# Half of a mixture product moved into an earlier stage, and the retrieval's first gathers and routing rearranged

## The diff under test

In the chunk preparation, 16 units are added (eight token tiles times two halves of 512 columns): PE multiplies the attention half by its half of `w_out` (four matmuls) and adds the scaled residual (one matmul with a scaled identity), ACT copies the sum out of PSUM, SP stores it in HBM (`partial`) and reads the operands. In the retrieval stage the mixture product has four matmuls a half instead of eight; DVE adds the stored partial sum. The first head is routed between the products, all products come ahead of the remaining norms, the norms of tiles 2 and 3 and the routing of heads 2 to 7 are in the first tile's loop, and the gathers of the first head are issued as their slots come free: two as soon as the head is chosen, four after the last product, two after tiles 4 to 7 have been set down.

```diff
-def prepare_chunks(nc, ps, feat, mixT, consts, low_rank, params, chunks, gates):
-    ones = consts["ones"]
+def prepare_chunks(nc, ps, feat, mixT, consts, low_rank, params, chunks, gates, attended, x, w_out, partial):
+    ident, ones = consts["ident"], consts["ones"]
+    UNITS = 2 * TT
+    EACH = UNITS // HP
...
+        w = feat[:, 14 * SEQ:16 * SEQ].rearrange("p (k c) -> p k c", c=HALF)
+        at_b, x_b, sum_b = ([sb(f"{n}{b}", [P, HALF]) for b in range(2)] for n in ("at_b", "x_b", "sum_b"))
...
+            def load_w(n):
+                sp.dma_start(w, w_out[:, 0:4, n * HALF:(n + 1) * HALF]).then_inc(w_in, 16)
+
+            def load_unit(u):
+                i, n = u % TT, u // TT
+                if u >= 2:
+                    sp.wait_ge(united, seen(u - 1))
+                sp.dma_start(at_b[u % 2][:].rearrange("p (k t) -> p k t", t=P), attended[:, :, i * P:(i + 1) * P]
+                             ).then_inc(unit_in[u % 2], 16)
+                sp.dma_start(x_b[u % 2][:], x[i * P:(i + 1) * P, n * HALF:(n + 1) * HALF]).then_inc(unit_in[u % 2], 16)
+
+            def store_unit(u):
+                i, n = u % TT, u // TT
+                sp.wait_ge(aside, seen(u + 1))
+                sp.dma_start(partial[i * P:(i + 1) * P, n * HALF:(n + 1) * HALF], sum_b[u % 2][:]
+                             ).then_inc(set_by[u % 2], 16)
             for hp in range(2):
                 sp.dma_start(lr[hp][:], low_rank[hp]).then_inc(lr_in[hp], 16)
+            load_w(0)
+            for u in range(2):
+                load_unit(u)
...
+                    for u in range(EACH * hp + 2 * d, EACH * hp + 2 * d + 2):
+                        if u + 2 == TT:
+                            sp.wait_ge(united, seen(TT))
+                            load_w(1)
+                        if u + 2 < UNITS:
+                            load_unit(u + 2)
+                        store_unit(u)
             for d in range(2):
...
+                    if x < 2:
+                        after(pe, aside, EACH * (hp - 1) - 2 + 2 * x)
...
+            def unit(u):
+                bank = u % EACH
+                if u == 0 or u == TT:
+                    pe.wait_ge(w_in, seen(16 * (u // TT) + 16))
+                pe.wait_ge(unit_in[u % 2], seen(32 * (u // 2) + 32))
+                pe.wait_ge(sigs, seen(4 * min(u // EACH + 2, HP)))
+                after(pe, aside, u - EACH + 1)
+                into = ps[:, bank * HALF:(bank + 1) * HALF]
+                pe.matmul(into, scaled[:], x_b[u % 2][:], start=True, stop=False)
+                for k in range(4):
+                    last = pe.matmul(into, at_b[u % 2][:, k * P:(k + 1) * P], w[:, k, :], start=False, stop=(k == 3))
+                last.then_inc(united, 1)
             low_ranks(0)
             norms(0)
             out_gate(0)
+            pe.wait_ge(scaled_made, seen(1))
             for hp in range(HP):
                 if hp + 1 < HP:
                     low_ranks(hp + 1)
                     norms(hp + 1)
+                for u in range(EACH * hp, EACH * hp + 2):
+                    unit(u)
                 bonus(hp)
                 if hp + 1 < HP:
                     out_gate(hp + 1)
+                for u in range(EACH * hp + 2, EACH * hp + 4):
+                    unit(u)
...
+            def set_aside(hp, part):
+                for u in range(EACH * hp + 2 * part, EACH * hp + 2 * part + 2):
+                    act.wait_ge(united, seen(u + 1))
+                    after(act, set_by[u % 2], 16 * (u // 2))
+                    act.copy(sum_b[u % 2][:], ps[:, u % EACH * HALF:(u % EACH + 1) * HALF]).then_inc(aside, 1)
+            act.mul(scaled[:], ident[:], ALPHA).then_inc(scaled_made, 1)
             act.wait_ge(written, seen(1))
             front(0)
             root(0)
             for hp in range(HP):
                 decays(hp, 0)
+                if hp:
+                    set_aside(hp - 1, 1)
                 if hp + 1 < HP:
                     front(hp + 1)
                 decays(hp, 1)
+                set_aside(hp, 0)
                 if hp + 1 < HP:
                     root(hp + 1)
                 keep_gate(hp)
+            set_aside(HP - 1, 1)
...
+        w = more[:, 0:2, :].rearrange("p s c -> p (s c)").rearrange("p (k c) -> p k c", c=D)
+        spare = more[:, 2:4, :].rearrange("p s c -> p (s c)").rearrange("p (i c) -> p i c", c=D)
...
-        stage_in = [ahead] + [xt[(i - 1) % 3] for i in range(1, TT)]
-        (const_made, mix_in, w_in, ky_in, ln1_in, centred, squared, var_made, logged, rooted, finished, fin_links,
+        stage_in = [ahead[:]] + [t_[:] for t_ in xt] + [spare[:, i, :] for i in range(4)]
...
-        SUMS = ((7, 6),) + ((0, 1),) * (TT - 1)
-        routes = {(0, 0): (0, PH - 2), (0, 1): (0, PH - 1), (1, 0): (1, 0), (1, 1): (1, 1), (2, 0): (1, 2)}
-        choices = {(0, 0): (0, PH - 3), (0, 1): (0, PH - 2), (1, 0): (0, PH - 1), (1, 1): (1, 0), (2, 0): (1, 1),
-                   (2, 1): (1, 2)}
+        SUMS = (7, 6) + (0, 1, 7) * 4 + (0, 1)
+        routes = {(0, 1): (0, 3), (1, 0): (0, 4), (1, 1): (0, 5), (2, 0): (0, 6), (2, 1): (0, 7)}
+        routes.update({(3 + n // 2, n % 2): (1, n) for n in range(PH)})
+        choices = {(0, 0): (0, 2)}
+        choices.update({divmod(2 + n, 2): (0, 3 + n) for n in range(PH - 3)})
+        choices.update({divmod(7 + n, 2): (1, n) for n in range(PH)})
...
+        BATCHES = ((0, 2), (2, 5), (5, PH))
...
+            def fetch(i, e, first):
+                pool.wait_ge(chosen, seen(PH * i + e + 1))
+                for b in range(2):
+                    n = 2 * (PH * i + e) + b
+
+                    pool.sem_inc(apart, 1)
+                    pool.tensor_copy(picks[b][:], idx[:, ds(i * NSEL + (2 * e + b) * SLOTS, SLOTS)]
+                                     ).then_inc(picked, 1)
+                    pool.wait_ge(picked, seen(n + 1))
+                    for j in range(SLOTS):
+                        pool.wait_ge(spent[j], seen(n))
+                        if first and b == 0 and j == 2:
+                            pool.wait_ge(product, seen(2 * TT))
+                        if first and b == 0 and j == 6:
+                            for m in range(4, TT):
+                                pool.wait_ge(set_down[m], seen(16))
+                        pool.sem_inc(apart, 1)
+                        pool.indirect_dma_start(
+                            out=slot[j], out_offset=None, in_=uv,
+                            in_offset=bass.IndirectOffsetOnAxis(ap=picks[b][:, j:j + 1], axis=0),
+                        ).then_inc(landed[j], 16)
+            fetch(0, 0, True)
+            with pool.Fori(1, PH) as e:
+                fetch(0, e, False)
+            with pool.Fori(1, TT) as i:
                 with pool.Fori(0, PH) as e:
-                    pool.wait_ge(chosen, seen(PH * i + e + 1))
-                    for b in range(2):
-                        n = 2 * (PH * i + e) + b
-
-                        pool.sem_inc(apart, 1)
-                        pool.tensor_copy(picks[b][:], idx[:, ds(i * NSEL + (2 * e + b) * SLOTS, SLOTS)]
-                                         ).then_inc(picked, 1)
-                        pool.wait_ge(picked, seen(n + 1))
-                        for j in range(SLOTS):
-                            pool.wait_ge(spent[j], seen(n))
-                            pool.sem_inc(apart, 1)
-                            pool.indirect_dma_start(
-                                out=slot[j], out_offset=None, in_=uv,
-                                in_offset=bass.IndirectOffsetOnAxis(ap=picks[b][:, j:j + 1], axis=0),
-                            ).then_inc(landed[j], 16)
+                    fetch(i, e, False)
...
-            sp.dma_start(mixT[:, 0:4, :], attended).then_inc(mix_in, 16)
-            sp.dma_start(w, w_out).then_inc(w_in, 16)
-            for i in range(4):
-                sp.dma_start(stage_in[i][:], x[i * P:(i + 1) * P, :]).then_inc(x_in[i], 16)
+            sp.dma_start(stage_in[0], partial[0:P, :]).then_inc(x_in[0], 16)
+            sp.dma_start(w, w_out[:, 4:8, :]).then_inc(w_in, 16)
+            for i in range(1, TT):
+                sp.dma_start(stage_in[i], partial[i * P:(i + 1) * P, :]).then_inc(x_in[i], 16)
...
+            for n, i in enumerate(ORDER):
+                if i:
+                    sp.wait_ge(mix_normed, seen(n + 1))
+                    sp.dma_start(hidden[i * P:(i + 1) * P, :], stage_in[i]).then_inc(set_down[i], 16)
...
             def mix_half(i, n):
-                if i == 1:
+                h = 2 * i + n
+                if h == 2:
                     pe.wait_ge(finished, seen(3))
-                elif i:
-                    pe.wait_ge(mixed, seen(2 * i - 1 + n))
-                for k in range(KT):
-                    last = pe.matmul(ps[:, SUMS[i][n] * HALF:(SUMS[i][n] + 1) * HALF], mixT[:, k, i * P:(i + 1) * P],
-                                     w[:, k, n * HALF:(n + 1) * HALF], start=(k == 0), stop=(k == KT - 1))
```

(131 more changed lines are left out.)

30 lines of the change are left out of this document (10 added, 20 removed).

## The computation

```python
mix = jnp.concatenate([y_attn, y_rwkv], -1) @ w_out[l]        # both halves 512 wide
h = layer_norm(DEEPNORM_ALPHA * h + mix, ln1_g[l], ln1_b[l])
f = peer_ffn(h, peer_wq[l], peer_keys[l], peer_u[l], peer_v[l])
h = layer_norm(DEEPNORM_ALPHA * h + f, ln2_g[l], ln2_b[l])

def peer_ffn(h, wq, keys, u, v):            # 8 heads, 16 experts each out of 128*128
    q = (ht @ wq).reshape(t, 8, 2, 128)
    sc = einsum('thpc,hpnc->thpn', q, keys)
    s1, i1 = top_k(sc[:, :, 0], 16); s2, i2 = top_k(sc[:, :, 1], 16)
    cs, ci = top_k(all 256 sums of s1 and s2, 16)
    idx = i1[ci // 16] * 128 + i2[ci % 16]; gate = softmax(cs)
    # by chunks of 128 tokens
    z = einsum('cd,ced->ce', hc, u[ic]); y = einsum('ce,ced->cd', gc * gelu(z), v[ic])
```

## The kernel as it stood

| | before |
|---|---|
| median of three runs | 4376.7 us |
| the profiled execution's own time / its span | 4375.28 us / 4373.5 us |
| granted TensorE clock, mean | 0.938 |
| busy, of the span | PE 81%, DVE 58%, ACT 29%, POOL 32% |
| gathered (software queue) | 1073.81 MB, 59.4% of 16 engines' span |
| one half of a mixture product (L1306) | 7.03 us |
| last mixture product ends / first gather issued | about 1679 us / 1680.59 us |
| chunk preparation 540 to 680 us, mean granted clock by 20 us | 0.51 to 0.83 |

### Its profile

One profiled execution on the slowest core, in us unless ns is written; L12 is line 12 of the kernel. 1 busy time (PEld: TensorE's weight loads), 2 busy tenths in 40 slices (PEclk: granted clock), 3 DMA queues, 4 the chain that ended last, 5 costly groups with the idle time before them and its releaser, 6 DMA issues.

```text
span 4373.5 us, 49486 instructions
## 1 busy us (share of the span) xinstructions
PE 3535.8 (81%) x13404; PEld 2045.5 (47%) x13404; DVE 2540.5 (58%) x5442; ACT 1281.5 (29%) x3619; POOL 1415.1 (32%) x1238
## 2 busy tenths in 40 slices
PE   8986644999999898887887887887887887887776
PEld 3434413999999744443333333333333333333322
DVE  2215483444444258866666676676666666667444
ACT  0003461233223222322333333333333333333222
POOL 0000001000000002454554554554554554554553
PEclk9987766999999799999999999999999999999999
DMA  2110043111111146998998999998999999999997
GB/s 78 38 44 10 16 150 101 35 43 41 34 35 32 53 169 250 417 421 356 421 421 367 422 421 370 422 421 366 421 422 376 415 421 390 403 421 408 407 421 328
DMA packets 266999, 1179.55 MB, mean 270 GB/s; under 512 B 88896, under 2 KB 126400, under 8 KB 134080
## 3 DMA queue, kind: packets, MB, share of 16 engines
q0 software_dynamic: 147456, 1073.81, 59.4%
q1 hardware_dynamic: 119488, 105.08, 7.4%
HBM read 1147.87 MB, written 30.93 MB: 270 GB/s over the span
## 4 chain that ended last, share of the span: by engine, by line
DVE 20%; DMA 17%; PE 14%; issue 10%; ACT 2%; POOL 2%; DVEq 1%; ACTq 0%; POOLq 0%; SPq 0%
DMA mixT<-in_uv,ex_picks 12%; PE ps L1372 8%; DVE ex_more L1626 5%; DMA ex_more<-in_uv,ex_picks 5%; DVE mixT L1626 3%; PE ps L1326 3%; PE ps L1306 2%; POOL mixT L1235 1%; DVE ex_hot L1604 1%; DVE ex_hot L1601 1%; DVE ex_row L1606 1%; DVE ex_sc L1564 1%; DVE ex_i L1570 1%; DMA ex_ahead<-hidden 1%; DVE ex_at L1570 1%
## 5 line engine op out<-in xcount | busy, mean ns | idle before, releaser
L1372 PE MATMUL ps<-mixT,ex_diag 128*128 128x512 f32 x2048 | 943.6, 604 | 220.3 <-ACT ex_diag L1468 220.3
L1372 PE MATMUL ps<-ex_more,ex_diag 128*128 128x512 f32 x2048 | 938.0, 601 | 210.6 <-ACT ex_diag L1468 210.5
L1235 POOL DMA_INDIRECT mixT<-in_uv,ex_picks x512 | 674.5, 1317 | 752.5 <-PE ps L1372 658.6
L1626 DVE CUSTOM_DVE_ANT_0 mixT<-mixT,ex_hc 128x1024 f32<-128x1024 f32 x512 | 617.2, 1224 | 399.5 <-DMA mixT<-in_uv,ex_picks 373.7
L1626 DVE CUSTOM_DVE_ANT_0 ex_more<-ex_more,ex_hc 128x1024 f32<-128x1024 f32 x512 | 616.8, 1225 | 332.6 <-DMA ex_more<-in_uv,ex_picks 310.7
L1235 POOL DMA_INDIRECT ex_more<-in_uv,ex_picks x512 | 620.1, 1211 | 554.6 <-PE ps L1372 432.5
L1372 PEld LDWEIGHTS ps<-mixT,ex_diag 128*128 128x128 f32 x2048 | 376.4, 191 | 727.7 <-issue 373.9
L1372 PEld LDWEIGHTS ps<-ex_more,ex_diag 128*128 128x128 f32 x2048 | 369.3, 190 | 695.9 <-issue 369.2
L1460 ACT ACTIVATE ex_act_z<-ex_z 128x2 f32<-128x2 f32 x512 | 104.1, 203 | 1416.3 <-DVE ex_z L1626 1416.1
L1468 ACT ACTIVATE ex_diag<-ident,ex_wt 128x128 f32<-128x128 f32 x1024 | 346.9, 386 | 0.0
L169 PE MATMUL ps<-xT,pr_w 128*128 128x512 f32 x640 | 277.1, 596 | 18.0 <-DMA pr_w<-in_w_tiles 18.0
(11 more groups left out here) (282 smaller groups left out, 3767.5 us busy)
## 6 DMA issues: line engine op xcount, KB each, us to landing
chunks<-pc_st SPq DMA_DIRECT2D x16, 1280.0 KB, 6.5
rc_dia<-chunks SPq DMA_DIRECT2D x256, 64.0 KB, 2.5
rc_stk<-chunks SPq DMA_DIRECT2D x32, 384.0 KB, 3.7
pr_w<-in_w_tiles SPq DMA_DIRECT2D x20, 512.0 KB, 3.3
feat<-in_wq SPq DMA_DIRECT2D x8, 1024.0 KB, 11.9
mixT<-in_uv,ex_picks POOLq DMA_INDIRECT x512, 11.7
ex_more<-in_uv,ex_picks POOLq DMA_INDIRECT x512, 12.1
xT<-in_x_t SPq DMA_DIRECT2D x2, 2048.0 KB, 9.5
```

The lines of the kernel that those rows point to most:

```text
L1235: pool.indirect_dma_start(out=slot[j], out_offset=None, in_=uv, in_offset=bass.IndirectOffsetOnAxis(ap=picks[b][:, j:j + 1], axis=0),).the ...
L1372: last = pe.matmul(ps[:, m * HALF:(m + 1) * HALF], diag[:, j, :], slot[j][:, D + m * HALF:D + (m + 1) * HALF], start=False, stop=False)
L1626: dve.tensor_tensor_reduce(slot[j][:, 0:D], slot[j][:, 0:D], hc[:], 1.0, 0.0, ALU.mult, ALU.add, z[:, j:j + 1]).then_inc(dotted, 1)
```

## On the chip

The kernel needs nearly the same time, 0.25% less.

The changed kernel takes 4364.6 us (median of 13 runs, 4359.0 to 4370.5) against 4375.7 us before (also 13 runs, 4373.0 to 4377.6); the ratio is 0.9975 (95% interval 0.9966 to 0.9983), so 11 us or 0.25% faster. The profiled execution has a span of 4363.3 us, against 4373.5 us.

What follows compares the result with a forecast made beforehand. Gathers fill the DMA engines in the retrieval, so the first tile's dot products' start counts: 39 us gained there against 38 lost in preparation, about -1 us, leaning to less loss: 4374 us, 8 in 10 within 4352 to 4394.

Steps and rivals of the forecast that it cites:

- the three terms: Retrieval and preparation: first dots 49 us earlier, some 10 us not absorbed in the first tile, 38 us lost in preparation.
- the end: End of the chunk preparation: two units, a copy and a store follow the last bonus matmul, adding about 12 us.
- the last pair: Chunk preparation, last head pair: some 4 us lost, against about 11 us in each of two other head pairs.
- slow case: Chunk preparation: PE runs units at the last bonus matmuls' 0.9 us each, losing 60 us instead of 38: 4398 us.
- that sum: Mixture stage: DVE's walk from head 0's choice through norms, a choice, gates and copy to dots at about 1649, 49 us earlier.
- some 10 us not absorbed: First tile: 14 choices instead of 11 and two more norms exceed what the gathers' time hides, by some 10 us.

## Review

### Why the prediction was right, and 9 us too slow in its sum

The main cause of the measured 11 us: the mixture stage reaches the first tile's dot products 53 us sooner, the chunk preparation ends 32 us later, and the first tile takes 12 us more (by one profiled execution of each kernel, whose spans differ by 10.2 us). The forecast had these as 49, 38 and 10, and called the likeliest time 4374 us; measured were 4364.6 us against 4375.7, inside the range of 4352 to 4394 and 0.25% faster (0.17 to 0.34%). To more than 0.2% faster it gave 0.36. The sum of the three terms missed by 8 us: the mixture stage gained 4.4 us more and the preparation lost 5.8 us less than forecast, and the first tile lost 2.2 us more.

**The chunk preparation.** The forecast: two units of ten PE instructions stand ahead of the next head pair's low-rank matmuls, on a chain for which DVE already waits, so 11 us are lost in each of two head pairs, 4 in the last and 12 at the end, 38 in all. Measured on DVE, at the instruction that waits for ACT's decay factors as DVE stages a head pair for HBM: 10.7, 10.5 and 2.3 us, then 7.7 to the next stage, with 1 us of difference from before the first pair, 32 in all. That most of it is PE's time in line is shown: with one matmul a unit instead of five and all loads, copies and stores kept, 22 of the 32 us went away (4342.9 us), and with no units all of them (4332.2 us). The mis-sized terms are the last pair, 4 forecast and 2.3 measured, and the end, 12 forecast and 7.7 measured. At the end the two units and ACT's copy behind them took 9.5 us. The store added nothing to that: 6.45 us lie between the copy and the next stage, as 6.35 us did between the last bonus matmul (PE's sum for the attention bonus of a head pair) and the next stage before. And that bonus matmul, for which the forecast allowed no change, took PE 3.78 us before and 1.98 us after, at a granted clock of 0.50 and of 1.00. Around it, PE was granted 0.59 from 650 to 690 us before, with 9.92 us busy of 40; after, it was granted 0.86 from 680 to 700 us, with 19.45 us busy of 20, and 1.00 from 700 to 720 us. The Trainium skill says in "TensorE: Matmul & The Clock Gate", Part 1, that "the default state is throttled, and activity releases the throttle"; the trace agrees, 3.78 us against 1.98 us for the same four instructions. So the added work paid 1.8 us of itself back there. Among the bonus matmuls it did so only there: behind gaps of PE of 4.9 to 5.8 us, the other three pairs' bonus matmuls took 3.68, 3.78 and 3.78 us after, as they had before. The forecast's slow case (units at 0.9 us an instruction and 60 us lost) did not come, as four matmuls of a unit took 3.60 us for their eight instructions.

**The mixture stage.** The forecast added up DVE's instructions to a first dot product 49 us sooner; it was 53. One step was missed: PE makes the last group's variance sums behind the first half of the mixture product. That half took 7.11 us and now takes 3.67 us, so the last group of the RWKV normalisation, and with it the first hidden tile, is ready 3.4 us sooner. Everything else in that sum held to about 1 us.

Neither part of the change makes the 53 us by itself. With the products moved out and the order of before kept, the stage gains 23 us, and as the preparation still costs 33, the kernel is slower than before (4383.9 us). With the new order and products of full length it gains nothing (4390.2 us). Together they gain 53, 31 more than the sum of the two. The reason lies in two engines whose lines were about equally long: before, a tile cost PE two halves, a query, transposes and scores, 17.85 us from start to start and without a break (1599.76 to 1617.61 us), and DVE two additions, a norm and a choice, 17.6 to 18.0 us. Cutting PE's line alone leaves DVE's 17.6 to 18.0 us a tile; cutting DVE's line (three choices and two norms put into the first tile) leaves it waiting for PE's products: with them at full length the last one is made 54.6 us later after the stage's start than in the changed kernel, and the first tile starts 54.6 us later.

**The gathers.** The change also issues the first head's gathers while the mixture runs. The forecast gave this no time: in it DVE's norms and choices alone set the first dot product. With all eight held back until 1664 us the kernel took 4363.8 us, the same. Starting transfers sooner is worth nothing here: the ninth waits for a slot that only the loop frees.

**The first tile.** The forecast: 14 choices instead of 11 and two norms, some 10 us not absorbed; measured were 12.2, and 9 to 11 in four other kernels with the same loop. The size was about right, but the forecast did not say which part of DVE's load was the cause. With the norms put ahead of the tile, and the 14 choices kept, the tile took 331.9 us against 331.1 before, so the choices by themselves cost about 0.8 us, and the two norms are the rest. On DVE the first of them took 9.2 us and not the 5.5 us that a norm takes ahead of the tile, as it waited 3.94 us for ACT's square root, which the forecast did not see. Eight dots and a choice take DVE about as long as eight gathers take the DMA engines, 20 us, and so a choice just fits. A norm on top of them does not: slots come free late, and in the first 150 us of the tile the gathers moved 53.60 MB, against 58.54 MB without the norms. At the 420 GB/s of the undisturbed windows that is 11.8 us, and the tile never gets them back, as the DMA engines are busy throughout afterwards (share 1.01 from 1826 to 1976 us). Of the 11.8 us some 2.5 are the two tiles' own stores of 512 KB, which the norms bring with them (an estimate from the same 420 GB/s). The time of the whole kernel was nearly the same either way (4366.9 and 4364.6 us, measured in different sessions whose runs of the kernel before agree to 0.2 us): from the start of the mixture stage to the end of the first tile both took the same, 470.8 us in the changed kernel and 470.6 us. So an 11 us block of DVE costs about 11 us ahead of the tile or within it.

What stays open: how the 10.7 us that remain with one matmul a unit divide between ACT's copies, the last store and the matmul; and how the first tile's loss divides between DVE's norms, the wait for ACT and the two stores, as no kernel took one of these out alone.

### What to carry to other kernels

Work moved into an earlier stage is free only where the engine's instruction order has a gap that nobody waits behind; here PE was busy for 60 of 160 us of that stage before the change, and 22 of its 32 us were still lost, because the added matmuls stood in line ahead of ones that ACT and DVE were waiting for; the pairs of units that fell into PE's 13.5 us gap ahead of a bonus matmul delayed nothing on PE, as that matmul still waited 4.9 us and more for DVE. Where two engines alternate with lines of nearly equal length, test the cut of either alone before crediting it: each may be worth little or nothing, and the pair more than their sum. Issuing transfers early pays only if something waits for those transfers; and in a loop bound by DMA, as this tile, the work of another engine was free while it fitted into one round of transfers (eight dots and a choice, 20 us) and cost in full beyond it (two norms).

### What the runs showed of the hardware that was not expected

The same four matmul instructions took 3.78 us at the end of the chunk preparation before, at a granted clock of 0.50, and 1.98 us after, at 1.00. Before, they followed 19.1 us in which PE was idle; after, 2.5 us of idle time and four units, 18 us of matmuls back to back. In windows of 20 us, the granted clock was 0.59 with PE busy for 1.14 us of 20 (660 to 680 us, before) and 1.00 with PE busy for 18.19 us of 20 (600 to 620 us, after). Filling PE's idle time made a neighbour on the chain faster only once: the other three bonus matmuls, also behind units but after 4.9 to 5.8 us without one, stayed at 3.68 to 3.78 us and a granted clock of 0.50 to 0.51.
